# Two chained transformer blocks on one core: six more slabs of the input projection by seven block products

## The chip, the cores and the metric

One core of one Trainium2 chip. The time is the device time of one execution in microseconds, the median of the runs of a kernel. Lower is better. TensorE is the matrix engine, VectorE, ScalarE and GpSimd are the others (PE, DVE, ACT and POOL in rows of the profile); SyncE issues the loads of weights.

## The reference, cut to what matters

A first block of two hybrid layers is followed by a second block of another make, which the change doesn't touch. All is float32; there are 256 tokens of width 1024. The part of a hybrid layer that matters:

```python
h = layer_norm(ALPHA * x + 0.5 * swiglu(x, ffn1_w_gu, ffn1_w_down), ...)
(dn_q, dn_k, dn_v, dn_b, dn_a, dn_z, sw_q, sw_k, sw_v, xa_q, gates) = split(h @ w_in)
o_dn = deltanet_branch(dn_q, dn_k, dn_v, dn_b, dn_a, dn_z, ...)   # conv + silu, chunked delta rule, * silu(dn_z)
o_sw = sliding_window_attention(sw_q, sw_k, sw_v, swa_sinks)
o_xa = memory_cross_attention(xa_q, mem_n, w_mem_kv)
merged = sum(sigmoid(gates) * einsum(branches, w_branch))
h = layer_norm(ALPHA * h + merged @ w_out, ...)
...
```

The delta rule works on chunks of 64 tokens and inverts a unit triangular matrix of each chunk; the kernel does that in six levels of doubling block size.

## The kernel before, in words

Weights come through a ring of three buffers as slabs of 128 x 2048 numbers (1 MB). SyncE loads slab n once TensorE has finished slab n-3. `w_in` is 25 slabs (WIN_AT + w, w from 0 to 24): 0 to 5 are the delta rule's queries, keys and values; 6 and 7 its output gate `z`; 8 and 9 the cross attention's queries `xaq`; 10 and 11 the sliding window's queries `swq`; 12 (half a slab) its keys; 13 to 24 the branch gates. Every slab gives 256 output channels for 256 tokens.

Slabs 0 to 12 are projected directly by `project(w)` (line 430 in `two_tiles`): 16 matmuls of 128x256, one PSUM bank of 512 columns, banks 0, 1, 2 in turn, and one ScalarE activation that empties the bank. Slabs 13 to 24 are done by seven products of half the size where a direct product has eight (the Winograd form of Strassen's scheme). GpSimd makes four sums of the slab's quarters beforehand (`gate_weight_sums`, lines 2014 to 2019, each 128x512; the sums of the tokens are made once a layer), TensorE makes 28 matmuls of 128x128 (line 760: four products in the bank GATE_Y, three in GATE_X), ScalarE copies both banks to SBUF (lines 1196 and 1202), and VectorE puts the outputs together by five additions in `gate_outputs` (lines 1835 to 1843: three results of 128x128, two of 128x256). The seven-product form also serves the feed-forward layers.

There is no scheduler. Each engine has one queue, in the order in which its function is written, and semaphores between them. In the stretch around slabs 6 to 12 the queues do this, in order:

- TensorE: slabs 6, 7; sums of squares for the norm of keys and queries (line 721); slabs 8, 9; transposes of keys and values (line 733); slabs 10, 11; the chunk products of keys and queries (line 747); slab 12 (line 693); then the first half of level 0 of the inversion (line 792), which waits for `lt` and `a_ready`; the cross attention's scores (line 822); the first gate's Y products.
- VectorE: the convolution's taps for slabs 0 to 5 (lines 1690 and 1693); decay differences (line 1711); `at_` times beta (line 1718); reciprocal and multiply for the keys (lines 1721, 1723) and for the queries (lines 1725, 1727); products of keys and values in token form (`kbe`, `ktail`, `vb`, lines 1741 to 1746); two memsets of `qkT` (line 1762); `at_`, `qkT` and `qdec` (lines 1764 to 1771); `lt` (line 1775).
- ScalarE: exponentials of the decays; the evacuations of 6 and 7 with Silu (line 1178); four square roots (line 1182); the evacuations of 8 to 11 and 12 (lines 1186, 1189).
- GpSimd: nothing until the sums of slab 13.

Of the kernel before, what the change touches and what calls it, by code (L numbers as in the profile page):

```python
# [10 lines left out]
ALU = mybir.AluOpType  # L11
# [3 lines left out]
P = 128  # L15
D = 1024
KC = D // P
T = 256
# [24 lines left out]
STREAM_BANK = [w % BANKS for w in range(GATES_FROM)]  # L43
STREAM_USE = [STREAM_BANK[:w].count(STREAM_BANK[w]) for w in range(GATES_FROM)]
GATE_SLABS = WIN_SLABS - GATES_FROM
GATE_X, GATE_Y = 0, 1
# [23 lines left out]
GU_AT = (0, FC + GATE_SLABS)  # L70
SUMS_AT = (0, W_SLABS + GATE_SLABS)
# [76 lines left out]
def first_block(nc, stack, bank, x_tok, x_in, x_rows, stream, values_ba, params, mem_rows, mem_ln, ln_rows, consts):  # L148

    sem, sig, in_turn = signals_of(nc, stack)  # L150
    with ExitStack() as ctx:
# [106 lines left out]
        def gate_sum(j, q):  # L258

            if j % 2 == 0:  # L260
                if q == 4:
                    flat = conv[:, :, :].rearrange("p a t -> p (a t)")
                    return [flat[:, k * P:k * P + P] for k in range(KC // 2)]
                return [pad[:, q - 1, k // 2, CONV_TAPS - 1 + k % 2 * P:CONV_TAPS - 1 + k % 2 * P + P] for k in range(KC // 2)]
            flat = gate_sum_rows(j, q)
            return [flat[:, k * P:k * P + P] for k in range(KC // 2)]

        def gate_sum_rows(j, q):

            if j % 2 == 0:  # L270
# [3 lines left out]
            if j < GATE_OWN:  # L274
                return hid[:, 16 * T + (q - 1) * HALF:16 * T + q * HALF]
            home = (by_tile(kbe), by_tile(vb))[(q - 1) // 2]
            return home[:, (q - 1) % 2 * HALF:(q - 1) % 2 * HALF + HALF]

        def gate_part(j, a, b):

            return gate_parts[j % 2].rearrange("p (b t) -> p b t", t=P)[:, a:b, :]
# [37 lines left out]
        gu_done = sig("gu_done", 2 * FC + GATE_SLABS)  # L319
        gu_summed = sig("gu_summed", 2 * FC + GATE_SLABS)  # L320
        t_ready = sig("t_ready", 2 * W_SLABS + GATE_SLABS)
# [17 lines left out]
        stream_free = [sig(f"stream_free{b}", STREAM_BANK.count(b) + GATE_SLABS * (b in (GATE_X, GATE_Y))) for b in range(BANKS)]  # L339
        conv_done = sig("conv_done", 12)  # L340
        silu_done = sig("silu_done", 12)
# [76 lines left out]
        def tensor(pe, during_last):  # L418
# [226 lines left out]
            for l in range(DEPTH):  # L645
# [33 lines left out]

                def project(w):  # L680

                    weights = slab(l, WIN_AT + w)
                    out = bank[STREAM_BANK[w]]
                    if w < BANKS:
                        pe.wait_ge(mem_evac.sem, mem_evac.at(l, 4))
                    else:
                        pe.wait_ge(stream_free[STREAM_BANK[w]].sem, stream_free[STREAM_BANK[w]].at(l, STREAM_USE[w]))
# [65 lines left out]
                def gate_half(i):  # L753

                    j = i // 2
                    w = ring[:, (WIN_AT + GATES_FROM + j) % RING]

                    def product(b, n, weights, rhs):
                        for k in range(KC // 2):
                            last = mm(bank[b][:, n * P:n * P + P], weights[k], rhs[:, k, :], start=(k == 0), stop=(k == KC // 2 - 1))  # L760
                        return last

                    def own(at):
                        return [w[:, at + k, :] for k in range(KC // 2)]

                    if i % 2 == 0:
                        slab(l, WIN_AT + GATES_FROM + j)
                        pe.wait_ge(t_ready.sem, t_ready.at(l, W_SLABS + j + 1))
                        free = stream_free[GATE_Y]
                        pe.wait_ge(free.sem, free.at(l, STREAM_BANK.count(GATE_Y) + j))  # L770
                        product(GATE_Y, 1, gate_sum(j, 1), gate_x_sums[:, 0])
                        product(GATE_Y, 0, gate_sum(j, 3), gate_x_sums[:, 2])
                        product(GATE_Y, 2, gate_sum(j, 4), x[:, KC // 2:KC, P:T])
                        product(GATE_Y, 3, own(3 * KC // 2), gate_x_sums[:, 3]).then_inc(gu_done.sem, 1)
                    else:
                        free = stream_free[GATE_X]
                        pe.wait_ge(free.sem, free.at(l, STREAM_BANK.count(GATE_X) + j))
                        product(GATE_X, 2, gate_sum(j, 2), gate_x_sums[:, 1])
                        product(GATE_X, 0, own(0), x[:, 0:KC // 2, 0:P])
                        product(GATE_X, 1, own(KC // 2), x[:, KC // 2:KC, 0:P]).then_inc(slab_done.sem, 1)  # L780
# [32 lines left out]
                def xa_scores_of(h):  # L813

                    if h == 0:
                        pe.wait_ge(stream_free[2].sem, stream_free[2].at(l, STREAM_BANK.count(2)))
# [33 lines left out]
                def sw_scores_of(i):  # L850

                    if i == 0:
                        pe.wait_ge(xa_br.sem, xa_br.at(l, 2))
                    else:
# [184 lines left out]
        def scalar(act, step, during_last):  # L1039
# [63 lines left out]
            for l in range(DEPTH):  # L1103
# [34 lines left out]
                def evac_done(instruction, w):  # L1138
                    instruction.then_inc(stream_free[STREAM_BANK[w]].sem, 1)

                def projected(w):
                    act.wait_ge(slab_done.sem, slab_done.at(l, WIN_AT + w + 1))
                    return bank[STREAM_BANK[w]]
# [2750 lines left out]
```

## Time and profile before

| | us |
|---|---|
| median of 3 runs | 3065.66 (3065.11 to 3065.84) |
| the profiled execution | 3066.11 |
| its span in the profile | 3064.3 |
| TensorE busy | 2883.7 (94%) |
| VectorE busy | 2014.2 (66%) |
| ScalarE busy | 996.3 (33%) |
| GpSimd busy | 987.9 (32%) |

Busy time is that of the instructions of an engine; TensorE's weight loads overlap its matmuls and are a row of their own in the page. The first block takes about the first third of the span. Each float32 matmul stands in the trace as two records, so 16 matmuls are "x32".

### The profile page before, as it was taken

Reading aid. Unit: us, or ns where it says so; the run is one execution under the profiler, and the core shown is the slowest. Engines: PE = TensorE matmul, PEld = TensorE weight load, DVE = VectorE, ACT = ScalarE, POOL = GpSimd, SP = SyncE. Lnnn points to the kernel's source line nnn. Section 1 sums busy time; section 2 is a strip of 40 time slices with the busy share of each in tenths; the row PEclk is TensorE's granted clock in tenths of the full one; section 3 lists DMA queues with packets and bytes.
Section 4 is the critical chain, followed back from the end, with each engine's and each line's share of the span. In section 5 each row is a group of like instructions: output and inputs, shape, how many; then the busy total and the mean of one; then the engine's idle time right before and its main releaser. Section 6 shows DMA issues by size and latency. Waiting matters only on the chain.

```text
span 3064.3 us, 39414 instructions
## 1 busy us (share of the span) xinstructions
PE 2883.7 (94%) x14668; PEld 1939.3 (63%) x14668; DVE 2014.2 (66%) x4446; ACT 996.3 (33%) x2628; POOL 987.9 (32%) x664
## 2 busy tenths in 40 slices
PE   8999999999999999999999988888989998888877
PEld 8957898995995899798685433333448553333322
DVE  7753664775874656476577866666656686666665
ACT  1112231110101324021264444444445454444443
POOL 0010340000001043000013566666641256666664
PEclk9999999999999999999999999999999999999999
DMA  6544333554454333455458999999995799999998
GB/s 236 179 172 137 118 101 135 179 179 165 167 187 163 131 111 111 140 204 221 149 213 330 421 421 421 421 421 421 421 377 203 293 421 421 421 421 421 421 421 360
DMA packets 119999, 831.72 MB, mean 271 GB/s; under 512 B 13440, under 2 KB 16000, under 8 KB 21376
## 3 DMA queue, kind: packets, MB, share of 16 engines
q0 software_dynamic: 74592, 536.90, 42.2%
q1 hardware_dynamic: 43632, 282.74, 26.0%
q10 hardware_dynamic: 1584, 9.56, 0.9%
q8 instruction: 116, 1.90, 0.2%
q14 instruction: 75, 0.61, 0.1%
HBM read 828.10 MB, written 1.05 MB: 271 GB/s over the span
## 4 chain that ended last, share of the span: by engine, by line
PE 67%; DMA 15%; ACT 6%; DVE 5%; POOL 4%; issue 3%; ACTq 0%; POOLq 0%; SPq 0%; DVEq 0%
PE bank L531 12%; PE bank L2823 12%; DMA arena<-table_uv,idx 10%; PE bank L591 8%; PE bank L430 6%; DMA ring<-table_uv,idx 5%; PE bank L518 5%; PE bank L760 4%; PE bank L2503 3%; PE bank L1024 3%; POOL arena L3642 3%; PE bank L2691 2%; PE bank L457 2%; ACT diag L3101 2%; POOL ring L3642 1%
## 5 line engine op out<-in xcount | busy, mean ns | idle before, releaser
L2823 PE MATMUL bank<-arena,diag 128*128 128x512 f32 x1316 | 639.7, 612 | 99.2 <-ACT diag L3101 91.3
L3642 POOL DMA_INDIRECT arena<-table_uv,idx x324 | 490.9, 1515 | 442.0 <-issue 155.2
L3532 DVE CUSTOM_DVE_ANT_0 arena<-arena 128x1024 f32<-128x1024 f32 x330 | 403.1, 1224 | 231.7 <-DMA arena<-table_uv,idx 228.8
L2823 PEld LDWEIGHTS bank<-arena,diag 128*128 128x128 f32 x1316 | 229.6, 190 | 418.2 <-ACT diag L3101 239.7
L2823 PE MATMUL bank<-ring,diag 128*128 128x512 f32 x728 | 359.9, 620 | 60.6 <-ACT diag L3101 58.1
L2034 POOL TENSOR_TENSOR x_tok<-arena,ktail 128x1024 f32<-128x1024 f32 (+1 forms) x10 | 22.0, 2202 | 1003.5 <-ACT arena L1053 1003.5
L3642 POOL DMA_INDIRECT ring<-table_uv,idx x182 | 280.7, 1543 | 168.4 <-PE bank L2823 88.4
L3081 ACT ACTIVATE dots<-dots 128x1 f32<-128x1 f32 x512 | 103.5, 202 | 640.0 <-DVE dots L3532 635.6
L3532 DVE CUSTOM_DVE_ANT_0 ring<-ring,arena 128x1024 f32<-128x1024 f32 x182 | 222.9, 1225 | 134.5 <-DMA ring<-table_uv,idx 131.8
L2823 PEld LDWEIGHTS bank<-ring,diag 128*128 128x128 f32 x728 | 129.3, 193 | 241.3 <-ACT diag L3101 143.1
L3101 ACT ACTIVATE diag<-cst,dots 128x128 f32<-128x128 f32 x504 | 202.4, 402 | 47.8 <-PE bank L2823 1.1
L518 PE MATMUL bank<-x,ring 128*128 128x128 f32 x1408 | 173.3, 277 | 9.6 <-DMA ring<-stream 9.3
L518 PEld LDWEIGHTS bank<-x,ring 128*128 128x128 f32 x1408 | 165.8, 194 | 11.2 <-issue 8.2
L430 PE MATMUL bank<-x,ring 128*128 128x256 f32 x768 | 167.1, 379 | 0.0
L430 PEld LDWEIGHTS bank<-x,ring 128*128 128x128 f32 x768 | 145.6, 190 | 21.3 <-issue 1.9
L3098 ACT ACTIVATE dots<-dots,soft 128x1 f32<-128x1 f32 x504 | 148.4, 294 | 16.2
L2503 PE MATMUL bank<-xn,ring 128*128 128x256 f32 x448 | 99.4, 380 | 0.0
L2014 POOL TENSOR_TENSOR pad<-ring 128x512 f32<-128x512 f32 x12 | 15.2, 1269 | 251.4 <-DMA ring<-stream 197.2
L2503 PEld LDWEIGHTS bank<-xn,ring 128*128 128x128 f32 x448 | 84.6, 190 | 14.3 <-issue 3.2
L591 PE MATMUL bank<-ring,hid 128*128 128x512 f32 x184 | 86.7, 592 | 0.0
L531 PE MATMUL bank<-Q,ring 128*128 128x128 f32 x528 | 70.0, 276 | 0.6 <-DVE X L1414 0.4
L531 PEld LDWEIGHTS bank<-Q,ring 128*128 128x128 f32 x528 | 64.2, 192 | 1.1 <-DVE X L1414 0.8
(747 smaller groups left out, 5013.6 us busy)
## 6 DMA issues: line engine op xcount, KB each, us to landing
ring<-stream SPq DMA_DIRECT2D x238, 1024.0 KB, 4.9
ktail<-ln_rows ACTq DMA_DIRECT2D x6, 1024.0 KB, 5.0
arena<-stream SPq DMA_DIRECT2D x6, 1024.0 KB, 9.8
arena<-table_uv,idx POOLq DMA_INDIRECT x336, 20.6
ring<-table_uv,idx POOLq DMA_INDIRECT x182
arena<-mem_rows SPq DMA_DIRECT2D x2, 1024.0 KB, 9.8
more<-stream SPq DMA_DIRECT2D x2, 1024.0 KB, 8.5
cst<-stream SPq DMA_DIRECT2D x2, 1024.0 KB, 7.7
```

The source lines that it names most:

```text
L430: last = mm(out[:, half * T:half * T + T], w[:, half * KC + k, :], rhs[:, k, :], start=(k == 0), stop=(k == KC - 1))
L518: mm(out[:, lo:lo + P], w[:, at_k + k, :], x[:, at_k + k, 0:P], start=(k == 0), stop=(k == KC // 2 - 1))
L531: last = mm(out, weights[:, k, :], rhs[:, k, :], start=(k == 0), stop=(k == KC // 2 - 1))
L591: return mm(bank[W_ACC[i]][:, :], lhs, rhs, start=(w == 0), stop=(w == DOWN_SLABS - 1))
L760: last = mm(bank[b][:, n * P:n * P + P], weights[k], rhs[:, k, :], start=(k == 0), stop=(k == KC // 2 - 1))
L2503: last = mm(out_[:, half * T:half * T + T], w[:, half * KC + k, :], rhs[:, k, :], start=(k == 0), stop=(k == KC - 1))
L2823: last = mm(bank[4 + 2 * tt + half][:, :], diag[:, n % DIAGS, :], row_slot(l, n)[:, D + 512 * half:D + 512 * half + 512], start=(h == 0 an ...
L3081: value = fn(dots[:, tt, k:k + 1], dots[:, tt, k:k + 1], ACT.Gelu)
L3098: step.did(fn(dots[:, tt, k:k + 1], dots[:, tt, k:k + 1], ACT.Copy, scale=soft[:, h % 2, tt, k:k + 1]))
L3101: fn(diag[:, n % DIAGS, :], c_("ident"), ACT.Copy, scale=dots[:, tt, k:k + 1]).then_inc(diag_ready.sem, 1)
L3532: v.tensor_tensor_reduce(u, u, tok[:, tt, :], 1.0, 0.0, ALU.mult, ALU.add, dots[:, tt, k:k + 1]).then_inc(u_used.sem, 1)
L3642: g.indirect_dma_start(out=row_slot(l, n), out_offset=None, in_=peer_uv, in_offset=number).then_inc(row_loaded[PLACE[l][n]], 16)
```

## The change

Slabs 6 to 11 are made by seven products too. The slabs made so are listed in `SEVENS`; their X bank is 0 and their Y bank 1 or 2 by turns up to slab 11, and 1 for the gates. GpSimd's queue now has four operations for each of the slabs 6 to 11 ahead of those of slab 13 (with two buffers of sums in `hid`, so the sums of a slab wait until the slab two before it is done). ScalarE has two copies for each of these slabs, and one Silu over all of `z` afterwards. VectorE has `seven_outputs(w)`, the five additions, for 6 and 7 ahead of the keys' reciprocal, for 8 ahead of the queries' reciprocal, for 9 behind `vb`, for 10 behind the memsets and for 11 behind the first two maxima of the cross attention.

```diff
-STREAM_BANK = [w % BANKS for w in range(GATES_FROM)]
-GATE_X, GATE_Y = 0, 1
+SEVENS = tuple(range(6, SW_SLAB)) + tuple(range(GATES_FROM, WIN_SLABS))
+SEVEN_X = 0
+SEVEN_Y = {w: 1 + w % 2 if w < SW_SLAB else 1 for w in SEVENS}
...
                 def project(w):
 
+                    if w in SEVENS:
+                        seven_y(w)
+                        seven_x(w)
+                        return
...
+                def seven_y(w):
+
+                    slab(l, WIN_AT + w)
+                    pe.wait_ge(t_ready.sem, t_ready.at(l, W_SLABS + SEVENS.index(w) + 1))
+                    b, use = stream_use(w)
+                    pe.wait_ge(stream_free[b].sem, stream_free[b].at(l, use))
+                    seven_product(b, 1, seven_sum(w, 1), gate_x_sums[:, 0])
+                    seven_product(b, 0, seven_sum(w, 3), gate_x_sums[:, 2])
+                    seven_product(b, 2, seven_sum(w, 4), x[:, KC // 2:KC, P:T])
+                    seven_product(b, 3, own_blocks(w, 3 * KC // 2), gate_x_sums[:, 3]).then_inc(gu_done.sem, 1)
+
+                def seven_x(w):
+
+                    b, use = stream_use(w, 1)
+                    pe.wait_ge(stream_free[b].sem, stream_free[b].at(l, use))
+                    seven_product(b, 2, seven_sum(w, 2), gate_x_sums[:, 1])
+                    seven_product(b, 0, own_blocks(w, 0), x[:, 0:KC // 2, 0:P])
+                    seven_product(b, 1, own_blocks(w, KC // 2), x[:, KC // 2:KC, 0:P]).then_inc(slab_done.sem, 1)
...
+                def seven_y(w):
+
+                    n = SEVENS.index(w)
+                    if w not in (6, 7, GATES_FROM, GATES_FROM + 1):
+                        act.wait_ge(gu_summed.sem, gu_summed.at(l, FC + n - 1))
+                    act.wait_ge(gu_done.sem, gu_done.at(l, FC + n + 1))
+                    b = stream_use(w)[0]
+                    fn(seven_part(w, 3, 7).rearrange("p b t -> p (b t)"), bank[b][:, :], ACT.Copy).then_inc(stream_free[b].sem, 1)
+
+                def seven_x(w):
+
+                    act.wait_ge(slab_done.sem, slab_done.at(l, WIN_AT + w + 1))
+                    fn(seven_part(w, 0, 3).rearrange("p b t -> p (b t)"), bank[SEVEN_X][:, 0:3 * P],
+                       ACT.Copy).then_inc(stream_free[SEVEN_X].sem, 1)
...
-                for w in (6, 7):
-                    evac_done(fn(z[:, 2 * (w - 6):2 * (w - 6) + 2, :].rearrange("p h t -> p (h t)"),
-                                 projected(w)[:, :], ACT.Silu), w)
+                seven_y(7)
+                seven_x(7)
...
+                act.wait_ge(gu_summed.sem, gu_summed.at(l, FC + SEVENS.index(7) + 1))
+                fn(by_head(z), by_head(z), ACT.Silu).then_inc(silu_done.sem, 1)
+                for w in range(8, SW_SLAB):
+                    seven_y(w)
+                    seven_x(w)
...
+                def seven_outputs(w):
+
+                    for second in range(2):
+                        b, use = stream_use(w, second)
+                        dve.wait_ge(stream_free[b].sem, stream_free[b].at(l, use + 1))
+                    block = [seven_part(w, n, n + 1)[:, 0, :] for n in range(7)]
+                    out = seven_rows(w)
+                    step.did(v.tensor_tensor(out[:, 0:P], block[0], block[1], ALU.add))
+                    step.did(v.tensor_tensor(block[2], block[0], block[2], ALU.add))
+                    step.join()
+                    step.did(v.tensor_tensor(seven_part(w, 0, 2), block[2].unsqueeze(1).broadcast_to([P, 2, P]),
+                                             seven_part(w, 3, 5), ALU.add))
+                    step.join()
+                    step.did(v.tensor_tensor(out[:, 3 * P:4 * P], block[0], block[4], ALU.add))
+                    v.tensor_tensor(out[:, P:3 * P].rearrange("p (b t) -> p b t", t=P), seven_part(w, 0, 2), seven_part(w, 5, 7),
+                                    ALU.add).then_inc(gu_summed.sem, 1)
...
-                if j >= 2:
-                    pool.wait_ge(slab_done.sem, slab_done.at(l, slab - 1))
+                if n >= 2:
+                    pool.wait_ge(slab_done.sem, slab_done.at(l, WIN_AT + SEVENS[n - 2] + 1))
...
-                        for j in range(GATE_SLABS):
-                            gate_weight_sums(l, j)
+                        for w in SEVENS:
+                            seven_weight_sums(l, w)
```

VectorE's queue at the two reciprocals, before (names in brackets are the semaphores that a row waits for; `decay_by_act` are ScalarE's exponentials, `l2_by_act` its square roots):

```order
L1718 TENSOR_TENSOR at_<-dec,bank 128x512 [waits gates_by_pe,decay_by_act]
L1721 RECIPROCAL arena<-arena 128x1024 [waits l2_by_act]
L1723 TENSOR_TENSOR kT<-kT,arena 128x1024 [waits dve_step]
L1725 RECIPROCAL arena<-arena 128x1024 [waits l2_by_act]
L1727 SCALAR_TENSOR_TENSOR qT<-qT,arena 128x1024 [waits dve_step]
```

And with the change (lines are those of the changed kernel; `stream_free` counts ScalarE's copies of a bank):

```order
L1754 TENSOR_TENSOR z<-hid 128x128 [waits dve_step]
L1755 TENSOR_TENSOR z<-hid 128x256
L1781 RECIPROCAL arena<-arena 128x1024 [waits l2_by_act]
L1783 TENSOR_TENSOR kT<-kT,arena 128x1024 [waits dve_step]
L1748 TENSOR_TENSOR xaq<-hid 128x128 [waits stream_free0,stream_free1]
L1749 TENSOR_TENSOR hid<-hid 128x128
L1751 TENSOR_TENSOR hid<-hid 128x256 [waits dve_step]
L1754 TENSOR_TENSOR xaq<-hid 128x128 [waits dve_step]
L1755 TENSOR_TENSOR xaq<-hid 128x256
L1786 RECIPROCAL arena<-arena 128x1024 [waits l2_by_act]
L1788 SCALAR_TENSOR_TENSOR qT<-qT,arena 128x1024 [waits dve_step]
```

The additions of slab 8 now stand between the keys' multiply and the queries' reciprocal, and those of 6 and 7 (the end of the latter in the first two rows) ahead of the first reciprocal.

VectorE's queue between `vb` and `at_`, with the change (before, only the two memsets stood between them; `decay_by_dve` is VectorE's own earlier result):

```order
L1748 TENSOR_TENSOR xaq<-hid 128x128 [waits stream_free0,stream_free2]
L1749 TENSOR_TENSOR hid<-hid 128x128
L1751 TENSOR_TENSOR hid<-hid 128x256 [waits dve_step]
L1754 TENSOR_TENSOR xaq<-hid 128x128 [waits dve_step]
L1755 TENSOR_TENSOR xaq<-hid 128x256
L1824 MEMSET qkT 64x8x64 [waits decay_by_dve]
L1824 MEMSET qkT 64x8x64
L1748 TENSOR_TENSOR swq<-hid 128x128 [waits stream_free0,stream_free1]
L1749 TENSOR_TENSOR hid<-hid 128x128
L1751 TENSOR_TENSOR hid<-hid 128x256 [waits dve_step]
L1754 TENSOR_TENSOR swq<-hid 128x128 [waits dve_step]
L1755 TENSOR_TENSOR swq<-hid 128x256
```

The additions of slabs 9 and 10 are new here, both ahead of `at_`, the next row, and so ahead of `lt`.

TensorE's queue from the X products of slab 11 on, with the change (`delta_by_dve` are VectorE's keys, queries, `kbe` to `vb` and `a_ready`; `stream_free0` stands at slab 12 because it uses bank 0, the X bank of slab 11):

```order
L701 MATMUL bank<-gate_x_sums,hid 128x128 [waits stream_free0]
L701 MATMUL bank<-gate_x_sums,hid 128x128 x3
L701 MATMUL bank<-x,ring 128x128 x8
L799 MATMUL bank<-kT 64x64 [waits delta_by_dve]
L799 MATMUL bank<-kT 64x64 x15
L799 MATMUL bank<-qT,kT 64x64 [waits delta_by_dve]
L799 MATMUL bank<-qT,kT 64x64 x15
L745 MATMUL bank<-x,ring 128x256 [waits stream_free0,slab_loaded1]
L745 MATMUL bank<-x,ring 128x256 x7
L822 MATMUL bank<-cst,lt 64x64 [waits delta_by_dve,lt_ready]
```

Before, slab 11 was 16 matmuls of 128x256 that waited for bank 2 and the load alone; the rows behind it are the same, and the last row is the one that waits for `lt`. What moved is that slab 12 now waits for a copy that ScalarE makes behind VectorE's additions of slab 9.

## Rows read from the trace of the kernel before

**Rows 1.** The page: the span, busy time by engine, the slabs' loads

```profile
span 3064.3 us, 39414 instructions
...
PE 2883.7 (94%) x14668; PEld 1939.3 (63%) x14668; DVE 2014.2 (66%) x4446; ACT 996.3 (33%) x2628; POOL 987.9 (32%) x664
...
ring<-stream SPq DMA_DIRECT2D x238, 1024.0 KB, 4.9
```

**Rows 2.** The chain of waits, 225 to 420 us: start, length, what

```profile
249.91 41.44 PE bank L430 x192
...
294.82 13.81 PE bank L430 x64
...
343.46 3.65 PE bank L693 x16
347.11 1.08 PE bank L792 x32
...
350.11 3.57 PE bank L760 x32
...
399.06 2.68 PE bank L760 x24
```

**Rows 3.** Windows: stretch, length, then busy time of each engine (instructions)

```profile
294.80:347.10 52.30, 52.30 (x299) 44.34 (x298) 32.51 (x46) 14.27 (x23) 5.78 (x5) 1.00 0.33 117
1037.50:1089.80 52.30, 52.30 (x299) 44.34 (x297) 32.51 (x46) 14.26 (x23) 5.67 (x5) 1.00 0.34 116
347.10:416.60 69.50, 69.50 (x931) 66.68 (x931) 41.99 (x68) 22.39 (x48) 30.90 (x25) 1.00 0.28 92
```

**Rows 4.** VectorE's timeline: start, length, operation [idle before, and what ended it]

```profile
311.88 6.55 DVE L1721 RECIPROCAL arena<-arena 128x1024 f32<-128x1024 f32 x1 [8.55 <-ACT arena L1182]
...
333.37 0.48 DVE L1762 MEMSET qkT<- 64x512 f32 x1 [0.16 <-issue]
342.57 0.69 DVE L1764 TENSOR_TENSOR at_<-at_,bank 128x512 f32<-128x512 f32 x1 [8.72 <-PE bank L747]
343.51 1.40 DVE L1767 TENSOR_TENSOR qkT<-dec,bank 64x512 f32<-64x512 f32 x2 [0.24 <-PE bank L747]
...
346.15 0.68 DVE L1775 TENSOR_TENSOR lt<-at_,cst 128x512 f32<-128x512 f32 x1
```

**Rows 5.** ScalarE's timeline at the evacuation of slab 7

```profile
308.67 0.60 ACT L1178 ACTIVATE z<-bank 128x512 f32<-128x512 f32 x1 [4.16 <-PE bank L430]
```

**Rows 6.** GpSimd's timeline: first and last of the four sums of slab 16

```profile
369.25 1.27 POOL L2014 TENSOR_TENSOR hid<-ring 128x512 f32<-128x512 f32 x1 [6.45 <-PE bank L760]
...
373.17 1.26 POOL L2019 TENSOR_TENSOR hid<-ring,hid 128x512 f32<-128x512 f32 x1
```

**Rows 7.** VectorE's timeline: additions of three gate slabs, and a reciprocal

```profile
363.52 0.29 DVE L1835 TENSOR_TENSOR hid<-qT 128x128 f32<-128x128 f32 x1
...
364.72 0.42 DVE L1843 TENSOR_TENSOR hid<-qT 128x256 f32<-128x256 f32 x1
...
404.37 0.29 DVE L1835 TENSOR_TENSOR hid<-qT 128x128 f32<-128x128 f32 x1
...
407.49 0.42 DVE L1843 TENSOR_TENSOR hid<-qT 128x256 f32<-128x256 f32 x1
...
417.22 1.28 DVE L1835 TENSOR_TENSOR hid<-gate_parts 128x128 f32<-128x128 f32 x1
...
421.32 0.41 DVE L1843 TENSOR_TENSOR hid<-gate_parts 128x256 f32<-128x256 f32 x1
...
463.59 6.54 DVE L1947 RECIPROCAL Y<-Y 128x1024 f32<-128x1024 f32 x1
```

**Rows 8.** GpSimd's timeline beside the last two of these

```profile
417.08 1.27 POOL L2015 TENSOR_TENSOR vb<-ring 128x512 f32<-128x512 f32 x1
418.43 1.40 POOL L2017 TENSOR_TENSOR kbe<-ring,kbe 128x512 f32<-128x512 f32 x1
...
463.26 1.54 POOL L2019 TENSOR_TENSOR vb<-ring,kbe 128x512 f32<-128x512 f32 x1
```

More of the change, by code:

```diff
@@ L42, with stream_use @@
 SW_SLAB = 12
-STREAM_BANK = [w % BANKS for w in range(GATES_FROM)]
-STREAM_USE = [STREAM_BANK[:w].count(STREAM_BANK[w]) for w in range(GATES_FROM)]
-GATE_SLABS = WIN_SLABS - GATES_FROM
-GATE_X, GATE_Y = 0, 1
+SEVENS = tuple(range(6, SW_SLAB)) + tuple(range(GATES_FROM, WIN_SLABS))
+SEVEN_X = 0
+SEVEN_Y = {w: 1 + w % 2 if w < SW_SLAB else 1 for w in SEVENS}
+STREAM_BANK = [b for w in range(WIN_SLABS) for b in ((SEVEN_Y[w], SEVEN_X) if w in SEVENS else (w % BANKS,))]
+STREAM_AT = [w + sum(u < w for u in SEVENS) for w in range(WIN_SLABS)]
+def stream_use(w, second=0):
+    at = STREAM_AT[w] + second
+    return STREAM_BANK[at], STREAM_BANK[:at].count(STREAM_BANK[at])
 GATE_OWN = 6
@@ L256, in weight_sum, with seven_sum_rows @@
             return space[(q - 1) // 2][:, (q - 1) % 2 * HALF:(q - 1) % 2 * HALF + HALF]
[L258 to L270, printed above, removed]
+        def seven_sum_rows(w, q):
+            if w > SW_SLAB and w % 2 == 1:
                 if q == 4:
@@ L338, in first_block @@
         ba_done = sig("ba_done", 1)
-        stream_free = [sig(f"stream_free{b}", STREAM_BANK.count(b) + GATE_SLABS * (b in (GATE_X, GATE_Y))) for b in range(BANKS)]
+        stream_free = [sig(f"stream_free{b}", STREAM_BANK.count(b)) for b in range(BANKS)]
         conv_done = sig("conv_done", 12)
-        silu_done = sig("silu_done", 12)
+        silu_done = sig("silu_done", 13)
         beta_ready, a_exp, a_ln = in_turn("ba_by_act", 1, 1, 1)
@@ L678, in tensor, with seven_product, own_blocks @@
                 last.then_inc(ba_done.sem, 1)
+                def seven_product(b, n, weights, rhs):
+                    for k in range(KC // 2):
+                        last = mm(bank[b][:, n * P:n * P + P], weights[k], rhs[:, k, :], start=(k == 0), stop=(k == KC // 2 - 1))
+                    return last
+                def own_blocks(w, at):
+                    return [ring[:, (WIN_AT + w) % RING, at + k, :] for k in range(KC // 2)]
+                def seven_y(w):
[13 more added lines that the diff above has]
+                    seven_product(b, 1, own_blocks(w, KC // 2), x[:, KC // 2:KC, 0:P]).then_inc(slab_done.sem, 1)
                 def project(w):
+                    if w in SEVENS:
+                        seven_y(w)
+                        seven_x(w)
+                        return
                     weights = slab(l, WIN_AT + w)
-                    out = bank[STREAM_BANK[w]]
+                    b, use = stream_use(w)
+                    out = bank[b]
                     if w < BANKS:
@@ L753, in gate_half @@
                 def gate_half(i):
[L755 to L764, printed above, removed]
-                    if i % 2 == 0:
[L767 to L774, printed above, removed]
-                    else:
[L776 to L780, printed above, removed]
+                    if i % 2 == 0:
+                        seven_y(GATES_FROM + i // 2)
+                    else:
+                        seven_x(GATES_FROM + i // 2)
                 def level_left(lev):
```

114 lines of the change are left out of this document (59 added, 55 removed).

## The prediction, made before the changed kernel ran

> **What bounds the kernel now.** I read the page first. TensorE is busy for 94% of the span and no other engine for more than 66% [rows 1]: the question is whether TensorE ever waits where the edit sits. The chain of waits, read from 225 us to 420 us, says that it doesn't: every piece is TensorE [rows 2]. The table of windows then gives the stretch of slabs 6 to 12: 52.30 us in layer 0, TensorE busy for all of it, and the same 52.30 us in layer 1; the stretch behind it, 69.50 us, is solid too [rows 3]. So a microsecond taken off TensorE here is worth one, and one of waiting put in costs one, with no idle time behind to soak it up.
>
> Then I read VectorE's timeline of this stretch, because TensorE's next instruction, the first half of level 0 at 347.11, waits for VectorE's `lt`, which ends at 346.15 + 0.68 = 346.83 [rows 2, 4]. The margin is 0.28 us. VectorE has idle time ahead of that: 8.55 us before the first reciprocal, 8.72 us before `at_` and 0.24 us before `qkT` [rows 4]. It is idle there because TensorE sets the pace. Those 17.5 us are what the new work has to fit into.
>
> **What TensorE gains.** Six slabs of direct projection took 41.44 us, 6.91 each [rows 2]. Seven products of a slab are already to be seen at the gates: the four of the Y bank 3.57 us, the three of the X bank 2.68 us, 6.25 together [rows 2]. The saving is 0.66 us a slab, for slabs 6 to 11 3.9 us a layer. With nothing new to wait for, TensorE would come to level 0 at 347.11 - 3.9 = 343.2, and the run would be 7.9 us shorter for both layers.
>
> **What ScalarE pays.** Two copies a slab in place of one evacuation of 0.60 us, and one activation over all of `z`. Ahead of the evacuation of slab 7 at 308.67 it was idle for 4.16 us [rows 5]. The number of table loads stays: Exp, Sqrt and Silu are each still used once, only in another order. Nothing for these.
>
> **What GpSimd pays.** Four operations a slab, from 369.25 to 373.17 + 1.26 = 374.43: 5.2 us [rows 6]. The sums of slab w+2 start when slab w is done; TensorE needs them a whole slab later, 6.25 us, in four of the six cases with other matmuls in between. For slabs 6 and 7 they wait only for the load (4.9 us to landing [rows 1]), long ahead. The margin is 1 us where it is smallest, so I cost this at nothing by itself. What it does to VectorE is another matter.
>
> **What VectorE pays.** Five additions a slab, exactly those of the gates. Their price has two ends. With GpSimd idle they run from 363.52 to 364.72 + 0.42 = 365.14: 1.6 us. With GpSimd at its sums they take 404.37 to 407.91, 3.5 us, or 417.22 to 421.73, 4.5 us [rows 7]. The single rows say why: the first 128x128 addition took 1.28 us instead of 0.29 and ended at 418.50, just behind GpSimd's operation of 417.08 + 1.27 = 418.35; GpSimd's next one took 1.40 us while an addition ran in it [rows 7, 8]. So one waits for the other, an instruction at a time. A reciprocal isn't held up: 6.54 us with GpSimd active until 464.80 [rows 7, 8].
>
> Which price applies is decided by when the two start. The additions of slab w can start when its X bank is copied, some 0.6 us after slab w is done; GpSimd's sums of slab w+2 start when slab w is done. They are set off by the same event, so they overlap by construction.
>
> **VectorE's path to `lt`.** TensorE ends slab 7 at 294.82 + 2 x 6.25 = 307.3; its X bank is copied by 307.9, and the additions of slab 7 start at 308.0. (Those of slab 6 start near 303.3, where the idle time before the reciprocal began, and are done by then even at 4.5 us: no cost.) In VectorE's queue follow: the additions of 7; the block from the first reciprocal to the second memset, with the additions of 8 inside it; those of 9; those of 10; then `at_` to `lt`. The fixed work is 311.88 to 333.85, 22.0 us, and 342.57 to 346.83 less the wait of 0.24, 4.0 us [rows 4]. That is 308.0 + 26.0 = 334.0, and four times the additions.
> - At 1.6 us each: 340.5, ahead of TensorE's 343.2. The gain is whole.
> - At 4.5 us each: 352.0, which is 4.9 us later than today.
> - I take 4.5 for slabs 7, 8 and 10. 7 and 10 start with or just after GpSimd's sums of 9 and 14; 8 falls on the end of those of 10 and the start of those of 11, as VectorE, at its reciprocals, comes late to it. For slab 9 I take 3.5, since its additions start (near 338) inside the sums of slab 13. Together 17.0 us: 351.0. To this 0.3 us for the multiply between the reciprocals, which also has two SBUF operands and falls into the sums of slab 10 (from nothing to one GpSimd operation, 1.2 us; I take the low part since there is a gap between its operations), and 0.3 us for a late start.
>
> The late start is this: the sums of slabs 6 and 7 run during the convolution's taps, which are SCALAR_TENSOR_TENSOR instructions with two SBUF operands; no row shows such a one beside GpSimd. Bounds: nothing, or one GpSimd operation for each of the two that it meets, 2.4 us, of which most is taken up by the idle time before slab 7's additions.
>
> The Trainium skill speaks against this change here. "SBUF — State Buffer", section "Who interferes with whom", says that a VectorE instruction with two SBUF inputs contends with a GpSimd instruction that reads SBUF, whoever comes second being blocked for the whole instruction, and that one with a single SBUF input does not. That agrees with the rows of `TENSOR_TENSOR` and of the reciprocal, and by it the taps would be held up as well: the late start would be up to 0.6 us instead of 0.3, the sum 0.6 us more over both layers.
>
> The sum: 334.0 + 17.0 + 0.3 + 0.3. So `lt` is there at 351.6 instead of 346.83, and level 0 starts at 351.6 instead of 347.11: **+4.5 us a layer**. On the way a second wait opens, inside the first: ScalarE's copy of slab 11's Y bank waits for the additions of slab 9 (near 342), and slab 12 waits for the X bank behind it; TensorE would end slab 12, 3.65 us of work, about 347, still ahead of 351.6, so it adds nothing. Behind level 0 VectorE has the additions of slab 11 as well; GpSimd is idle then (its next sums wait for slab 13), and TensorE has the memory attention's scores and 3.57 us of gate products to do before it needs VectorE again, so 1.6 us more is hidden. Layer 1 has the same windows [rows 3]: twice 4.5 is +9.0 us. The profiled execution took 3066.11 us (its span 3064.3 and 1.8 around it), 0.45 above the median of 3065.66. The sum on it is 3075.1, on the median 3074.7; I say 3075.
>
> **Rivals.** A measurement of this kernel can tell about 0.2%, 6.1 us, from no change. Per layer `lt` would have to be later than today by 3.1 us, that is the four additions cost 15.4 us together, 3.8 each.
> - *Half the waits.* If the additions of a slab wait once or twice, not three times (1.6 us and one wait of 1.0, the 1.28 less 0.29 above, is 2.6; the row of 3.5 has two), `lt` comes at 345.0 to 348.6: -1.8 to +1.8 us a layer against 346.83, 3062 to 3069. For it: the alternation depends on which engine asks first, and rows with 3.5 exist. Against it: the common start. Chance 0.2.
> - *The saving arrives (the other side).* Below 2.3 us for each the path falls behind TensorE's 343.2 and the time is 3057.8. It needs GpSimd's sums to be over when VectorE comes; with 5.2 us of sums for every slab, and slabs 6.25 us apart or little more, that doesn't happen four times. Chance 0.07.
> - *GpSimd late as well.* Every addition that gets in between holds GpSimd up by 0.3 to 0.4 us, its own quiet length, and the multiply by 1.2. If its sums of slab 10 or 11 come more than the margin late, TensorE waits at `t_ready`; a wait of up to 2 us there delays slabs 10 to 12 and, through slab 10's bank, VectorE: up to 2 us a layer more, 3077 to 3080. Chance 0.1.
>
> **How the numbers follow.** The forecast, 3070 to 3079, has 0.63. The range is 3065 to 3080: it takes in the upper two thirds of the second case and the third rival, and leaves out some 0.15. The chances: slower by over 0.2% 0.7 (forecast without its lowest edge, and the last rival); within 0.2% 0.22; faster 0.08.
>
> **What the profile after would show.** (1) L430's group has half its count, and the new product line about 6.25 us a slab; slabs 6 and 7 back to back end 1.3 us earlier. (2) VectorE's wait before the first reciprocal is nearly gone, and the 8.7 us before `at_` too. (3) The additions of slabs 7 to 10 show single 128x128 rows of 1.2 to 1.4 us. (4) TensorE waits before level 0 for VectorE `lt` by some 4 to 5 us, and before slab 12 for ScalarE by some 3. (5) From level 0 on the distances are as before. Wrong would be: additions near 1.6 us throughout, or a wait at `t_ready` longer than that at `lt`, or seven products dearer than 6.25 us.

## The result and the profile after

| | us |
|---|---|
| before, median of 5 runs on the same chip | 3065.11 (3062.96 to 3065.84) |
| after, median of 5 runs | 3077.72 (3074.75 to 3079.74) |
| ratio | 1.0043, 95% interval 1.0028 to 1.0057 |
| after, the profiled execution | 3074.75, its span 3072.9 |

The changed kernel is 12.6 us slower; I had said 3075, some 9 more. The page of the profile has these rows (busy time, share of the span and instructions of each engine):

```profile
span 3072.9 us, 40150 instructions
...
PE 2878.7 (94%) x14956; PEld 1943.5 (63%) x14956; DVE 2061.3 (67%) x4506; ACT 1003.6 (33%) x2642; POOL 1049.0 (34%) x712
```

TensorE works less than before [rows 1] by 5.0 us, and the span is 8.6 us longer: it waits more. The table of TensorE's waits from 225 to 1220 us, a stretch that holds slabs 6 to 12 of both layers, says where (total, times, longest). The second block starts only at 1498.19 us before the change, so the first block is about half of the span, not a third as stated above.

```profile
PE bank L745 <- ACT hid L1189: 7.1, 2, 3.6
PE bank L822 <- DVE lt L1838: 6.2, 2, 3.1
PE bank L905 <- DVE arena L1992: 1.4, 2, 0.7
PE bank L536 <- DMA ring<-stream: 1.2, 2, 0.7
PE bank L799 <- DVE vb L1807: 0.9, 2, 0.5
```

Line 745 is slab 12 and line 822 level 0. Before, neither waited: the two lines are not in the same table of the kernel before. The windows show the same (columns as in [rows 3]; the stretch from slab 6 to level 0 in layer 0): 57.20 us where it was 52.30, TensorE busy for 50.23 of them, and a mean granted clock of 0.97.

```profile
294.80:352.00 57.20, 50.23 (x439) 46.71 (x438) 53.93 (x74) 18.54 (x32) 32.02 (x25) 0.97 0.35 115
```

The chain of waits is TensorE alone before [rows 2]. After, it leaves TensorE at the end of slab 7 and comes back at level 0 (start, length, what):

```profile
249.77 41.44 PE bank L448 x192
...
294.68 12.61 PE bank L701 x112
307.31 0.50 ACT hid L1189
307.90 1.10 DVE z L1748
...
313.37 6.47 DVE arena L1781
319.90 2.05 issue
...
326.53 6.48 DVE arena L1786
...
351.54 0.61 DVE lt L1838
352.19 1.15 PE bank L822 x32
```

Slabs 6 and 7 took 12.61 us instead of 13.81, as priced. Level 0 started at 352.19; it was 347.11, and the trace's origin lies 0.14 us earlier against this work (slab 6 at 294.68 instead of 294.82), so it is 5.2 us late. VectorE's timeline between is this:

```profile
307.90 1.10 DVE L1748 TENSOR_TENSOR z<-hid 128x128 f32<-128x128 f32 x1 [0.17 <-ACT hid L1189]
308.93 1.35 DVE L1749 TENSOR_TENSOR hid<-hid 128x128 f32<-128x128 f32 x1
310.31 1.45 DVE L1751 TENSOR_TENSOR hid<-hid 128x256 f32<-128x256 f32 x1
311.80 1.24 DVE L1754 TENSOR_TENSOR z<-hid 128x128 f32<-128x128 f32 x1
312.96 0.41 DVE L1755 TENSOR_TENSOR z<-hid 128x256 f32<-128x256 f32 x1
313.29 6.54 DVE L1781 RECIPROCAL arena<-arena 128x1024 f32<-128x1024 f32 x1
319.87 2.16 DVE L1783 TENSOR_TENSOR kT<-kT,arena 128x1024 f32<-128x1024 f32 x1
```

The additions of slabs 8, 9 and 10, each from its first row to the instruction behind it:

```profile
321.95 1.35 DVE L1748 TENSOR_TENSOR xaq<-hid 128x128 f32<-128x128 f32 x1
...
326.45 6.54 DVE L1786 RECIPROCAL arena<-arena 128x1024 f32<-128x1024 f32 x1
...
339.43 0.96 DVE L1748 TENSOR_TENSOR xaq<-hid 128x128 f32<-128x128 f32 x1
...
342.62 0.48 DVE L1824 MEMSET qkT<- 64x512 f32 x1
...
343.79 1.30 DVE L1748 TENSOR_TENSOR swq<-hid 128x128 f32<-128x128 f32 x1
...
348.22 0.67 DVE L1827 TENSOR_TENSOR at_<-at_,bank 128x512 f32<-128x512 f32 x1
```

And GpSimd's timeline beside the additions of slab 7, the sums of slab 9:

```profile
307.42 1.44 POOL L2066 TENSOR_TENSOR hid<-ring 128x512 f32<-128x512 f32 x1 [1.16 <-PE bank L701]
308.82 1.31 POOL L2067 TENSOR_TENSOR hid<-ring 128x512 f32<-128x512 f32 x1
310.21 1.27 POOL L2069 TENSOR_TENSOR hid<-ring,hid 128x512 f32<-128x512 f32 x1
311.56 1.33 POOL L2071 TENSOR_TENSOR hid<-ring,hid 128x512 f32<-128x512 f32 x1
```

Four of the five additions of slab 7 end just behind a GpSimd operation (309.00 and 308.86, 310.28 and 310.13, 311.76 and 311.48, 313.04 and 312.89). The five take 5.4 us instead of the 1.6 of [rows 7]. The waits that VectorE had before [rows 4], 8.55 us ahead of the first reciprocal and 8.72 ahead of `at_`, are gone. The second layer is much the same: level 0 starts at 1099.50 where it was 1089.76, 9.7 us later, of which 5.1 to 5.2 is the first layer's and some 4.6 its own.

### The profile page after: what moved, and what is told of

Read it like the earlier page. It is cut to its first block, busy times and chain, and to the rows that moved or that the text cites. A ratio compares the mean times of both kernels' runs of the same rounds, so it can differ in the third digit from the quotient of the medians.

```text
span 3072.9 us, 40150 instructions
## 1 busy us (share of the span) xinstructions
PE 2878.7 (94%) x14956; PEld 1943.5 (63%) x14956; DVE 2061.3 (67%) x4506; ACT 1003.6 (33%) x2642; POOL 1049.0 (34%) x712
## 4 chain that ended last, share of the span: by engine, by line
PE 63%; DMA 16%; DVE 6%; ACT 6%; POOL 4%; issue 4%; ACTq 0%; POOLq 0%; SPq 0%; DVEq 0%
PE bank L549 12%; DMA arena<-table_uv,idx 11%; PE bank L2875 11%; PE bank L609 9%; PE bank L701 5%; PE bank L536 5%; DMA ring<-table_uv,idx 5%; PE bank L448 4%; PE bank L2555 3%; PE bank L1056 3%; POOL arena L3694 2%; PE bank L2743 2%; PE bank L475 2%; ACT diag L3153 2%; POOL ring L3694 1%
## 5 line engine op out<-in xcount | busy, mean ns | idle before, releaser
L3694 POOL DMA_INDIRECT arena<-table_uv,idx x324 | 497.2, 1535 | 445.1 <-issue 155.4
L3694 POOL DMA_INDIRECT ring<-table_uv,idx x182 | 273.6, 1503 | 168.9 <-PE bank L2875 85.5
L536 PE MATMUL bank<-x,ring 128*128 128x128 f32 x1408 | 173.3, 277 | 9.8 <-DMA ring<-stream 9.6
L536 PEld LDWEIGHTS bank<-x,ring 128*128 128x128 f32 x1408 | 165.8, 194 | 11.3 <-issue 8.3
L448 PE MATMUL bank<-x,ring 128*128 128x256 f32 x384 | 83.2, 379 | 0.0
L448 PEld LDWEIGHTS bank<-x,ring 128*128 128x128 f32 x384 | 72.8, 190 | 9.8
L701 PE MATMUL bank<-x,ring 128*128 128x128 f32 x576 | 70.2, 275 | 0.0
L2066 POOL TENSOR_TENSOR hid<-ring 128x512 f32<-128x512 f32 x18 | 23.4, 1298 | 136.0 <-DMA ring<-stream 88.6
```

Of the source, the lines that this page charges most:

```text
L448: last = mm(out[:, half * T:half * T + T], w[:, half * KC + k, :], rhs[:, k, :], start=(k == 0), stop=(k == KC - 1))
L536: mm(out[:, lo:lo + P], w[:, at_k + k, :], x[:, at_k + k, 0:P], start=(k == 0), stop=(k == KC // 2 - 1))
L3694: g.indirect_dma_start(out=row_slot(l, n), out_offset=None, in_=peer_uv, in_offset=number).then_inc(row_loaded[PLACE[l][n]], 16)
```

## The experiments

All are changes of the changed kernel, timed in several rounds beside the kernel before on the same chip. Where slab 6 starts at another point of the trace, I compare distances from there.

**GpSimd's sums as memsets.** For slabs 6 to 11, 13 and 14 the four sums are replaced by memsets of the same buffers, so some of the products of those slabs multiply zeros: this part is left out.

```diff
+                if w <= GATES_FROM + 1:
+                    for t in (t1, t3, t2):
+                        step.did(g.memset(t, 0.0))
+                        step.join()
+                    g.memset(t4, 0.0).then_inc(t_ready.sem, 1)
+                    return
```

> The changed kernel with GpSimd's four sums of slabs 6 to 11, 13 and 14 replaced by four memsets of the same buffers (those products then multiply zeros; outputs differ). GpSimd is as often busy there, but reads no SBUF. Theory A (VectorE's additions are dear because each waits for a GpSimd operation that reads SBUF): the additions of slabs 7 to 10 take 1.6 us each, the first reciprocal starts near 310.5 us instead of 313.3, lt is done before TensorE gets there, both waits of TensorE are gone and the time is about 3057 to 3059. Rival B (the additions are too much work as such, or the waits are those of a bank): at least half of the 5.1 us a layer stays, 3067 or more. Should memsets hold VectorE up too, the additions keep their 4 to 5 us.

Measured: 3059.94 us (3055.74 to 3062.07), ratio 0.9974 (0.9964 to 0.9985), 0.9 above the upper end of what was expected. VectorE's additions of slab 7, which start 0.5 us after the first memset (307.84, three of them in 1.69 us) and run beside them:

```profile
308.35 0.29 DVE L1748 TENSOR_TENSOR z<-hid 128x128 f32<-128x128 f32 x1 [2.73 <-ACT hid L1189]
308.56 0.28 DVE L1749 TENSOR_TENSOR hid<-hid 128x128 f32<-128x128 f32 x1
308.87 0.42 DVE L1751 TENSOR_TENSOR hid<-hid 128x256 f32<-128x256 f32 x1
309.33 0.29 DVE L1754 TENSOR_TENSOR z<-hid 128x128 f32<-128x128 f32 x1
309.54 0.42 DVE L1755 TENSOR_TENSOR z<-hid 128x256 f32<-128x256 f32 x1
310.86 6.55 DVE L1781 RECIPROCAL arena<-arena 128x1024 f32<-128x1024 f32 x1 [0.90 <-ACT arena L1236]
```

The five take 1.6 us. The chain of waits is all TensorE again, and level 0 starts 48.4 us behind slab 6 (343.57 and 295.21), 57.5 in the changed kernel, 52.3 before:

```profile
295.21 12.51 PE bank L701 x112
...
339.93 3.65 PE bank L745 x16
343.57 1.08 PE bank L822 x32
```

So the same VectorE instructions, the same ScalarE copies and the same number of products gain 3.9 us in the first layer, TensorE's whole saving, once GpSimd doesn't read SBUF. The memsets are also shorter than the sums (0.53 us for 1.27); but the additions of slab 7 ran beside four of them and didn't wait, so it isn't that GpSimd was idle. Nor is it that TensorE multiplied zeros: two slabs take 12.51 us in the next run too, where the sums are real. The second block starts 4.6 us earlier than before (1493.56, 1498.19), not 7.8: TensorE waits 2.7 us instead of 1.4 at the window's softmax, 1.97 of it in the first layer, and over the 9.1 us behind that wait its granted clock is 0.81 on average. The run "Who comes first" below is about this place.

**The additions left out.** The five additions of slabs 6 to 11 become one memset of the 512 outputs (`z`, `xaq`, `swq` are then zero: left out); GpSimd's sums stay.

```diff
                     out = seven_rows(w)
+                    if w < SW_SLAB:
+                        v.memset(out, 0.0).then_inc(gu_summed.sem, 1)
+                        return
```

> The changed kernel with the five additions of each of the slabs 6 to 11 replaced by one memset of the slab's 512 outputs (z and both queries are zeros; outputs differ). GpSimd's sums, the copies and the products stay. Theory A: about 0.6 us a slab instead of 1.6 to 5.4; recip starts near 310.5, what remains of the lock (the multiply after the first reciprocal, 1 us, and qdec or lt, up to 1 us) fits into the idle time, so that level 0 starts at 343.2 to 344 us and the time is 3057 to 3059. If GpSimd's sums or the Y and X banks were themselves late, TensorE would still wait for t_ready or for a bank, with 3063 or more.

Measured: 3064.28 us (3058.56 to 3066.13), ratio 0.9990 (0.9981 to 0.9999), profiled span 3060.7. That is 5 us above the 3057 to 3059 expected. In the trace the step itself is as expected: in the first layer level 0 starts 48.6 us behind slab 6 without a wait, in the second TensorE waits for `lt` for 1.2 us. Taking away either party takes away the delay (this run also takes away most of the additions' own time; the memset run doesn't). Where the rest of the median went is not shown; the profiled execution is 1.8 us under it, and behind the start of the second block, where nothing was changed, it took 4 us more than the memset run did. One thing seen here was not expected. With GpSimd at the sums, instructions that were there before take longer:

```profile
326.45 1.73 DVE L1791 SCALAR_TENSOR_TENSOR qT<-qT,arena 128x1024 f32<-128x1024 f32 x1
328.11 1.23 DVE L1797 TENSOR_TENSOR tiny<-tiny 128x8 f32<-128x8 f32 x1
329.26 1.43 DVE L1799 TENSOR_SCALAR tiny<-tiny,cst 128x8 f32<-128x8 f32 x2
```

In the changed kernel, where they fall between two groups of sums, the same three read 1.22, 0.16 and 0.36.

**Slab 12 without its wait.** Slab 12 goes to bank 1, so it doesn't wait for the copy behind slab 9's additions.

```diff
-STREAM_BANK = [b for w in range(WIN_SLABS) for b in ((SEVEN_Y[w], SEVEN_X) if w in SEVENS else (w % BANKS,))]
+STREAM_BANK = [b for w in range(WIN_SLABS) for b in ((SEVEN_Y[w], SEVEN_X) if w in SEVENS else (1 if w == SW_SLAB else w % BANKS,))]
```

> The changed kernel with slab 12 in bank 1 instead of bank 0, so that it no longer waits for ScalarE's copy of slab 11's X bank. Theory A (VectorE's path to lt sets the start of level 0): TensorE's wait of 3.6 us before slab 12 goes, the wait before level 0 grows from 3.1 to some 8 to 8.5 us (3.6 and the 1.6 that slab 12 took longer at the lower clock), level 0 still starts near 352.2 us and the time stays at 3075 to 3078. Rival C (the wait for the bank, with the clock falling behind it, is what costs): level 0 starts up to 5 us earlier and the time falls by 5 to 10 us, to 3067 to 3072.

Measured: 3081.81 us (3080.52 to 3083.71), ratio 1.0049 (1.0035 to 1.0063), against 3075 to 3078 expected. The ratio's interval overlaps that of the changed kernel; the profiled span is 5.8 us longer. Slab 12 now runs at once, in 3.72 us, and TensorE waits in one piece:

```profile
PE bank L822 <- DVE lt L1838: 16.9, 2, 8.5
```

That is 8.5 us a layer, about the two waits of the changed kernel and what slab 12 took longer there (3.6, 3.1 and 1.6). Level 0 starts 57.5 us behind slab 6, as in the changed kernel: the wait at slab 12 had cost nothing, level 0 is set by `lt`. The extra microseconds in the trace come from the clock. In the window after this wait it is granted at 0.69 on average, that is, partly at 1.2 GHz, half of 2.4:

```profile
353.30:363.00 9.70, 9.68 (x80) 8.73 (x82) 5.93 (x13) 3.21 (x9) 0.00 (x0) 0.69 0.01 2
```

Level 0's first half took 1.97 us instead of 1.15 and the scores 3.78 instead of 1.99. In the changed kernel the clock fell too, but while slab 12 ran (0.69 from 343.70 to 349.10, slab 12 in 5.33 us instead of 3.7), with `lt` not there before 352.14: hidden.

**Only slabs 6 to 8.** `SEVENS` without 9 to 11; these are projected directly again.

```diff
-SEVENS = tuple(range(6, SW_SLAB)) + tuple(range(GATES_FROM, WIN_SLABS))
+SEVENS = (6, 7, 8) + tuple(range(GATES_FROM, WIN_SLABS))
```

> The changed kernel with seven products for slabs 6, 7 and 8 only; 9, 10 and 11 are projected directly again. Theory A in doses: VectorE has the additions of 7 and 8 on its path (about 10.5 us with the multiply's wait) and none of 9 and 10. In the changed kernel's trace the second memset ends at 343.75 with 3.1 us of slab 9's additions before it, so here at 340.6; TensorE's chunk products are done at 341.5 (two us of saving in three slabs), so VectorE no longer sets the end. TensorE's saving of 3 x 0.66 = 2.0 us a layer is kept, less up to 0.3: about 3061 to 3062. If each slab cost the same share of the loss (10.4 us over six), it would be 3070.

Measured: 3066.88 us (3063.90 to 3069.74), ratio 0.9998 (0.9989 to 1.0007), against 3061 to 3062 expected. Level 0 starts 51.4 us behind slab 6, 0.9 earlier than before, with the additions of slabs 7 and 8 at 1.6 us each. The three slabs took 18.9 us instead of 20.7, a saving of 1.8 us (I had 2.0); 0.7 of it goes to a wait I had left out: slab 9 uses bank 0 again and waits for ScalarE's copy of slab 8's X bank, and takes 7.15 us instead of 6.91 behind that wait. That leaves the 0.9. In this execution it was lost 105 us later, at the softmax of the sliding window:

```profile
451.24 1.30 DVE L1982 TENSOR_TENSOR sm<-sm 128x16 f32<-128x16 f32 x1 [5.38 <-ACT sm L1344]
...
458.09 1.11 PE L904 MATMUL bank<-cst,arena 128*128 128x128 f32 x8 [1.97 <-DVE arena L1989]
459.02 3.58 PE L701 MATMUL bank<-gate_x_sums,pad 128*128 128x128 f32 x16
```

An addition of 16 columns took 1.30 us. GpSimd's second sum of slab 23 began at 451.24, in the same hundredth. TensorE waited 1.97 us for the multiply behind it (before: 0.72), and then its next 16 records of matmuls took 3.58 us instead of 2.02.

**The same, with the sums of slab 23 as memsets** (these sums are left out), to see whether that is all. The edit on top of the last one, its end cut:

```diff
+                if w == GATES_FROM + 10:
+                    for t in (t1, t3, t2):
+                        step.did(g.memset(t, 0.0))
...
```

> The kernel with slabs 6 to 8 by seven products, with GpSimd's sums of slab 23 alone replaced by memsets (its products multiply zeros; outputs differ). In the trace of that kernel the sum of 16 numbers in the sliding window's softmax took 1.30 us instead of 0.18, a GpSimd operation being 50 ns old; TensorE then waited 1.97 instead of 0.72 us before the transposes, and its clock fell for 3.4 us. If that is where the gain of three slabs went, the small sum is 0.2 us, TensorE waits for less than 0.7 us there, the clock doesn't fall in the first block, and the time is 3060 to 3063. If the three slabs' gain is lost elsewhere, it stays at 3066 to 3067.

Measured: 3062.49 us (3060.93 to 3063.75), ratio 0.9991 (0.9982 to 1.0000). The addition takes 0.17 us, the two multiplies 3.43 instead of 5.17, there is no wait, and the span is 3060.7 instead of 3067.0. The traces put the loss there. The medians only suggest it, since the interval of this run overlaps those of the kernel with slabs 6 to 8; and the edit takes away more than the loss, because before the change TensorE waited 0.72 us here too.

**Late additions.** All six slabs are made by seven products again. The additions of slabs 7 and 8 stand behind `vb`, those of 9 behind the first maxima and those of 10 and 11 behind the later ones, with parts in other buffers, so that the way to `lt` is shorter. The VectorE part of the edit:

```diff
-                seven_outputs(7)
...
-                seven_outputs(8)
...
+                for tt in range(TT):
+                    step.did(v.tensor_tensor(qdec[:, tt], qdec[:, tt], qT[:, :, tt * P:tt * P + P], ALU.mult))
+                seven_outputs(7)
+                seven_outputs(8)
```

> A version meant to beat both: all six slabs by seven products, but VectorE's additions moved out of the path to lt. Slab 9's parts go to the free half of the gates' parts, those of 10 and 11 to a part of the arena that is free until the attention's transposed probabilities; the additions of 7 and 8 and the qdec products stand behind vb, where VectorE would wait for TensorE, those of 9 behind the first two maxima, 10 and 11 behind the next two; Silu over z stands behind ScalarE's copies of slab 11. Theory A: VectorE is ready at lt by 343 us, TensorE waits for less than 0.5 us before slab 12 and level 0, which starts at 343.2 to 343.9 (before 347.1): a gain of 3.3 to 3.9 us a layer up to there. Behind it, the small sum of the sliding window's softmax may be held up by one GpSimd operation, as in the kernel with slabs 6 to 8 alone (1.1 us and a clock fall of 1.6 a layer), which would leave 1 us a layer: 3058 to 3064. If additions cost VectorE's path the same wherever they stand, it would be 3070 or more.

Measured: 3069.32 us (3065.11 to 3070.99), ratio 1.0009 (1.0000 to 1.0018), against 3058 to 3064 expected: better than the changed kernel, no better than before. `lt` was still late:

```profile
PE bank L826 <- DVE lt L1845: 7.7, 2, 4.0
```

VectorE's timeline shows why:

```profile
324.57 2.22 DVE L1795 SCALAR_TENSOR_TENSOR qT<-qT,arena 128x1024 f32<-128x1024 f32 x1
326.71 1.23 DVE L1801 TENSOR_TENSOR tiny<-tiny 128x8 f32<-128x8 f32 x1
327.86 1.42 DVE L1803 TENSOR_SCALAR tiny<-tiny,cst 128x8 f32<-128x8 f32 x2
...
336.29 1.25 DVE L1763 TENSOR_TENSOR z<-hid 128x128 f32<-128x128 f32 x1
337.46 1.50 DVE L1764 TENSOR_TENSOR z<-hid 128x256 f32<-128x256 f32 x1
338.88 1.27 DVE L1757 TENSOR_TENSOR xaq<-hid 128x128 f32<-128x128 f32 x1
```

What now runs beside the sums of slab 11 pays instead (3.1 us more than the quiet 1.22, 0.16 and 0.36), and the moved additions meet the sums of slab 13. Level 0 starts 52.7 us behind the first matmul of slab 6, by the timeline; before the change it was 52.4, so the wait has used up TensorE's whole saving. And the clock was granted at 0.50 for the 5.80 us after the wait, on work that counts. Each slab brings GpSimd over 5 us of sums, with gaps of 4 to 7 us only where TensorE has other matmuls between two slabs: here, moving the instructions only changed which of them meet the sums.

**Who comes first.** Two last runs on the softmax: the kernel with slabs 6 to 8 again, and the same with GpSimd's second sum of slab 23 waiting for the small addition.

```diff
                 step.did(g.tensor_tensor(t1, b12, b11, ALU.subtract))
+                if w == GATES_FROM + 10:
+                    pool.wait_ge(sw_added.sem, sw_added.at(l, 1))
                 step.did(g.tensor_tensor(t3, b22, b12, ALU.subtract))
```

> Slabs 6 to 8 by seven products, and GpSimd's second sum of slab 23 now waits for VectorE's small addition in the sliding window's softmax (128x16), so that the addition can't come second any more. Nothing is left out. If that addition and the multiplies behind it are where the kernel with slabs 6 to 8 lost its gain, the addition takes 0.17 us again instead of 1.30, the wait ahead of the transposes of the probabilities is back to 0.7 us a layer (2.0 without the edit), the clock doesn't fall there, and the profiled span is 3061 to 3063. It can't come down to the 3060.7 of the kernel whose sums of slab 23 were memsets, as the multiplies (128x1024) still meet GpSimd: 5.1 us instead of 3.4. Rival: the delay only moves GpSimd's sums of slab 23 behind, TensorE then waits for them (at the gate's product L701 or its t_ready) by the same amount, and the span stays at 3067.

> The kernel with slabs 6 to 8 alone by seven products once more, on the same chip as the one whose second sum of slab 23 waits: 3065 to 3068, with the addition of 1.30 us and the wait of 2.0 us a layer. If the addition's turn is decided by some 50 ns, it may also come first in one of the two layers in this run; then that layer has the 0.17 us and the 0.7 us without any edit, which would show the same thing.

Measured: with GpSimd's wait 3065.08 us (3063.69 to 3066.81), ratio 1.0001 (0.9992 to 1.0010), span 3063.1; without it 3064.52 us (3063.41 to 3065.58), ratio 0.9998 (0.9989 to 1.0008), span 3062.1. The kernel run again without an edit is the telling one. This time the addition came 0.05 us ahead of GpSimd's sum (451.55), in both layers:

```profile
451.50 0.17 DVE L1982 TENSOR_TENSOR sm<-sm 128x16 f32<-128x16 f32 x1 [5.32 <-ACT sm L1344]
...
457.15 1.09 PE L904 MATMUL bank<-cst,arena 128*128 128x128 f32 x8 [0.72 <-DVE arena L1989]
```

Two executions of the same program had a span of 3067.0 with the one order and 3062.1 with the other. Their traces account for it: TensorE's waits at line 904 are 4.0 us against 1.4 over both layers, and the 16 records behind them take 1.6 us longer each time. It is a difference between two profiled executions, on two chips, and not one of medians: against the kernel before, timed beside each on the same chip, the median is 0.1 us above for the first and 0.3 us below for the second.

How sharp the turn is, all traces with sums at this place show together. In 13 softmaxes the addition started 0.01 to 0.06 us ahead of GpSimd's second sum and took 0.17 or 0.18 us; the kernel before and the changed kernel are among them. In three it started in the same hundredth of a microsecond (both layers of the first run with slabs 6 to 8, and the first layer of the memset run) and took 1.30. That the order is what decides is read from this pattern and from the run with GpSimd's wait, which has the good order in both layers (0.17 us, and 0.9 us at L904), by an edit.

With the good order slabs 6 to 8 gain what the first stage gives: the second block starts 1.7 us earlier than before (1496.61 for 1498.36 in the chain of waits). The medians are too coarse for that. No version that computes everything is measurably faster than the kernel before.

## Why the prediction was right

The mechanism was right: additions that each wait for a GpSimd operation, on VectorE's path to `lt`, set the start of level 0. The sizes were near, in part because errors cancel.

- **TensorE's saving**: 3.9 us a layer predicted; the memset run has 3.9 (48.4 us against 52.3).
- **The additions**: 17.0 us for slabs 7 to 10. Measured from the start of the first to the next instruction: 5.4, 4.5, 3.2 and 4.4, that is 17.5. Slab 7 was under-priced by 0.9: all four of its first additions waited, not three. Slabs 8, 9 and 10 had three, two and three that waited; the rival with half the waits needed one or two each. Slab 6's cost nothing, as said, though only 0.17 us of idle time was left behind them.
- **The keys' multiply**: I took 0.3, it cost 0.9 (2.16 instead of 1.22), nearly the bound of one GpSimd operation. **The late start** was 0 and not 0.3. **The fixed work** was 25.8 us and not 26.0, and the first addition of slab 7 came 0.1 us earlier. Together that is 0.5 us: `lt` was done at 352.14 for 351.6 predicted.
- **The taps** were held up more than I allowed: three of them took 3.31 us instead of 1.53, and the convolution ended 1.9 us later (297.95 for 296.06). The idle time ahead of slab 7's additions took all of it, since they start on ScalarE's copy. Here I had read only half of the rule in the Trainium skill ("SBUF — State Buffer", "Who interferes with whom"): it exempts an instruction with at most one SBUF input only outside the modes that use two ports, and lists `tensor_scalar` among those that can enter such a mode and so contend. The trace agrees: two of the four first taps in this stretch, TENSOR_SCALARs that met GpSimd's sums, took 0.96 and 1.36 us instead of 0.35; the two that met none took 0.35.
- **The second wait inside the first**: I had 3 us at slab 12 and 4 to 5 at level 0. It was 3.6 and 3.1, the second smaller because slab 12 itself ran 1.6 us longer on a lower clock, which I had not thought of. Where the waits fall makes no difference to the start of level 0, since `lt` sets it, which the run with bank 1 shows.
- **The total**: 5.2 and some 4.6 us for the layers, +9.75 at the start of the second block (1507.94 for 1498.19), against +9.0. The profiled executions lie 8.6 us apart; the medians lie 12.6 apart, because the profiled execution before was 1.0 above its median and the one after 3.0 below, the fastest of its five. What those 3 us are stays open. The two slowest of the five had the lowest mean clock (0.993, at 3079.14 and 3079.74 us; here 0.996), which would fit a clock that falls behind the waits more often; but no trace of them exists, and executions of the kernel before with a mean clock of 0.995 and of 0.998 took the same time (medians of 3065.25 and 3064.98 us on one chip).
- **What the number can't tell**: the median of 3077.72 lies in the forecast and also in the third rival's 3077 to 3080. Only the trace separates them: a wait of TensorE for GpSimd's sums isn't in the list of waits.
- **Two slips in the working**, without effect: four additions of 1.6 us end at 340.4, not 340.5, and with the two terms of 0.3 us the additions would have to be below 2.15 us each, not 2.3, for the whole gain.

## What to carry to other kernels

The idle time of an engine that is busy for two thirds of the span isn't room for instructions with two SBUF inputs if GpSimd reads SBUF meanwhile. Price each such VectorE instruction, however small, at its own length and up to one GpSimd instruction, and each GpSimd instruction at up to one of VectorE's more. Look for what is set off by one event: here the end of a slab starts both the additions and the next sums. A gain of 1 or 2 us upstream can be lost to a turn decided by some 50 ns downstream, so look at the next stages before crediting it, and profile the same kernel twice.

## What the runs showed of the hardware

- How short the VectorE instruction is matters little: beside GpSimd's sums of 1.27 us a 128x8 addition took 1.23 us instead of 0.16, a 128x16 one 1.30 instead of 0.17. A RECIPROCAL of 128x1024 stayed at 6.54 us beside the sums.
- It goes the other way too: the sum beside the keys' multiply took 2.13 us instead of 1.27 (changed kernel, at 321.03).
- GpSimd's memsets (128x512, 0.53 us) didn't hold VectorE's additions up, though they write to SBUF: the five beside them took 1.6 us.
- A wait of TensorE is paid twice if the clock falls behind it and the work there counts. Level 0's first half and the scores took 2.6 us more after 8.3 us of waiting (1.97 and 3.78 us for 1.15 and 1.99), as much after 3.8 us (1.98 and 3.78), and nothing more after 3.1 (1.15 and 1.99). In the last case the clock had already been low (0.69) in slab 12 just before, behind a wait of 3.6 us, and the window of the wait itself reads 1.00 again.
